# A two-layer hybrid mixer step: residual and norm with channels on partitions, and bf16 weight copies for the second group

**Profiler page.** One profiled execution on the slowest core, in us unless ns is written; L12 is line 12 of the kernel. 1 busy time (PEld: TensorE's weight loads), 2 busy tenths in 40 slices (PEclk: granted clock), 3 DMA queues, 4 the chain that ended last, 5 costly groups with the idle time before them and its releaser, 6 DMA issues.

```text
span 5948.6 us, 67164 instructions; the slowest of 8 cores (5902.1 to 5948.6 us)
## 1 busy us (share of the span) xinstructions
PE 5327.6 (90%) x24740; PEld 2451.6 (41%) x24740; DVE 2158.8 (36%) x3450; ACT 1592.5 (27%) x2927; POOL 492.9 (8%) x932
## 2 busy tenths in 40 slices
PE   5786898899999997999977868999999998789997
PEld 2333343444444443444443434444444444334443
DVE  0436435334222233442225363554322224354223
ACT  1336433111111123711132464421111112381111
POOL 1000000110000000011100000000000000001110
PEclk7779998999999997999989999999999999799998
DMA  9320354674445485588884202234444348489998
GB/s 183 69 49 1 56 94 71 100 115 80 77 74 83 72 198 88 88 137 157 151 197 86 49 1 40 46 64 70 79 75 84 69 89 204 88 188 147 153 152 191
DMA packets 175295, 597.33 MB, mean 100 GB/s; under 512 B 19760, under 2 KB 26288, under 8 KB 168184
## 3 DMA queue, kind: packets, MB, share of 16 engines
q0 software_dynamic: 133632, 479.26, 48.5%
q1 hardware_dynamic: 41344, 113.78, 6.2%
HBM read 1030.44 MB, written 41.71 MB: 180 GB/s over the span
## 4 chain that ended last, share of the span: by engine, by line
PE 79%; DVE 8%; ACT 4%; DMA 4%; issue 4%; SPq 0%; DVEq 0%; POOL 0%; ACTq 0%; POOLq 0%
PE psum L347 74%; DVE arena L1036 2%; DVE smax L1220 2%; DMA arena<-w_ada 2%; DMA arena<-scr 1%; DVE psum L1289 1%; PE psum L517 1%; ACT arena L877 1%; PE psum L518 1%; PE psum L528 1%; PE psum L369 1%; DVE arena L1247 1%; ACT arena L842 1%; PE psum L387 1%; DMA arena<-x 0%
## 5 line engine op out<-in xcount | busy, mean ns | idle before, releaser
L347 PE MATMUL psum<-arena 128*128 128x512 bf16 x21360 | 4734.4, 385 | 128.5 <-DVE arena L1036 32.8
L347 PEld LDWEIGHTS psum<-arena 128*128 128x128 bf16 x21360 | 2108.5, 99 | 2730.3 <-issue 339.3
L1036 DVE TENSOR_TENSOR arena<-psum,arena 128x512 f32<-128x512 f32 (+3 forms) x700 | 475.0, 679 | 2532.3 <-PE psum L347 2307.1
L716 ACT ACTIVATE arena<-psum 128x512 f32<-128x512 f32 (+2 forms) x794 | 462.8, 591 | 2457.0 <-PE psum L347 2424.1
L1036 DVE TENSOR_TENSOR arena<-arena 128x512 f32<-128x512 f32 (+10 forms) x862 | 592.9, 706 | 124.8 <-ACT arena L918 26.8
L705 POOL DMA_DIRECT2D arena<-w_in x600 | 317.6, 530 | 3005.5 <-PE psum L347 2562.0
L1289 DVE SCALAR_TENSOR_TENSOR psum<-arena,pv,psum 128x512 f32<-128x512 f32 x336 | 253.5, 755 | 236.1 <-PE psum L347 201.0
L517 PE MATMUL psum<-arena 128*128 128x512 bf16 (+1 forms) x448 | 172.0, 384 | 152.6 <-ACT arena L842 150.6
L1220 DVE TENSOR_REDUCE smax<-psum 128x1 f32<-128x1280 f32 (+1 forms) x192 | 216.2, 1128 | 181.5 <-PE psum L518 153.8
L842 ACT ACTIVATE arena<-psum,smax 128x1280 bf16<-128x1280 f32 (+1 forms) x192 | 200.1, 1042 | 148.8 <-DVE smax L1220 125.9
L877 ACT ACTIVATE arena<-identb,pv 128x128 bf16<-128x128 bf16 x768 | 227.3, 388 | 0.0
(11 more groups left out here) (96 smaller groups left out, 1512.5 us busy)
## 6 DMA issues: line engine op xcount, KB each, us to landing
arena<-w_in POOLq DMA_DIRECT2D x600, 512.0 KB, 7.1
arena<-w_bproj POOLq DMA_DIRECT2D x128, 512.0 KB, 6.9
arena<-w_ada POOLq DMA_DIRECT2D x96, 512.0 KB, 8.6
arena<-w_out POOLq DMA_DIRECT2D x64, 512.0 KB, 8.6
scr<-arena SPq DMA_DIRECT2D x96, 256.0 KB, 10.0
arena<-scr SPq DMA_DIRECT2D x24, 1024.0 KB, 15.1
arena<-x SPq DMA_DIRECT2D x12, 1024.0 KB, 12.4
arena<-x SPq DMA_DIRECT2D x48, 256.0 KB, 14.8
```

The costliest lines, as they stand in the source:

```text
L347: ins = t.matmul(out, lhsT=a, rhs=b, start=(i == 0), stop=(i == len(pairs) - 1))
L716: a.activation(out=out, in_=bk(bank_of[key], 0, n, parts), func=func, scale=scale).then_inc(*act_tile.up(done or key))
L1036: d.tensor_tensor(out=out, in0=x, in1=y, op=op).then_inc(*dve_tile.up(key))
```

**Timings so far.**

- median of 3 runs: 5935.2 us (5923.74 to 6050.31)
- profiled execution: 5949.68 us, span of its slowest core 5948.6 us
- TensorE busy: 5327.6 us, 90%
- VectorE / ScalarE / GpSimd busy: 36% / 27% / 8%
- mean granted TensorE clock, slowest core: 0.938
- HBM read / written by this core: 1030.44 / 41.71 MB

**Reference program.**

```python
for l in range(DEPTH):                                   # 2 layers, D_MODEL = 2048
    shift, scale, gate = split(silu(cond) @ w_ada[l] + b_ada[l], 3)
    h = rms_norm(y, norm_w[l]) * (1 + scale) + shift
    proj = h @ w_in[l]                                   # feeds branches A, B, C, D and the merge gates
    # A: latent attention from low-rank q (512) and kv (256), both with an RMS norm
    q = rms_norm(q_a, q_norm_w) @ w_qb
    c_kv = rms_norm(kv_a[..., :256], kv_norm_w)          # with k_pe: the new cache, an output for context
    y_a = softmax_attention(q, k, v) * silu(g_a)
    # B: gated conv 3, C: pooling, D: GLU, conv 31, LayerNorm, swish
    outs = einsum('blic,icd->blid', branches, w_bproj)
    merged = sum(sigmoid(merge_logits) * outs)
    y = y + gate * (merged @ w_out)
y_out = rms_norm(y, final_norm_w)
```

**Patch.** The host now hands over x, the cache and the outputs transposed, and the residual in HBM has channels on partitions. The norm's sum of squares is taken with squares on ScalarE, adds on VectorE and one float32 matmul with ones; the modulation is a per-partition scale and shift. The gate units of A are spread over the low-rank stage, the attention's order is changed, and the turning of modulation rows into columns comes after other work. While group 0 runs, every weight slot is stored to HBM as bf16, and group 1 loads that copy. Cut to its core:

```diff
 # pool_program (weights)
+            def copy_out(n):
+                wkey = worder[n]
+                if wkey[0] == "ada" or wkey[2] != 0:
+                    return
...
+                pool.wait_ge(w_in_slot[n % NW], wkey)
+                pool.h.dma_start(out=wcopy[l][place[(l, what)]][:, 0:size], in_=wslot(n)[:, 0:size]).then_inc(*w_copied[n % NW].up(wkey, 16))
...
                 if n >= NW:
+                    old = worder[n - NW]
                     pool.wait_ge(pe_tile, w_last[n - NW])
+                    if old[0] != "ada" and old[2] == 0:
+                        pool.wait_ge(w_copied[n % NW], old)
+                if wkey[0] != "ada" and wkey[2] == 1:
...
+                    src = wcopy[wkey[1]][place[what]][:, 0:size]
                 pool.h.dma_start(out=wslot(n)[:, 0:size], in_=src).then_inc(*w_in_slot[n % NW].up(wkey, 16))
+                if n >= 5:
+                    copy_out(n - 5)
 # TensorE, low rank
-            def rms_sum(l, g, name, nch, th):
...
-                group(bk(b), [(ones, sq_v(c)) for c in range(nch)], key)
+            def square_sum(src, made, key, freed):
+                pe.wait_ge(*made)
+                b = claim(key, act_tile, freed)
+                group(bk(b), [(ones, src)], key)
...
+                ga_units(0, f0)
+                for th in range(gs.NH):
+                    square_sum(sq_v(0) if th == 0 else sq_v(1), (dve_tile, (l, g, "qadd", th)), (l, g, "qsum", th), (l, g, "qrt", th))
+                for th in range(gs.NH):
+                    square_sum(ksq_v(th), (dve_tile, (l, g, "kadd", th)), (l, g, "ksum", th), (l, g, "krt", th))
+                ga_units(f0, f1)
...
+                        ga_units(*ga_share(gs, h * gs.NH + th))
...
-                for c in range(8):
-                    for th in range(gs.NH):
-                        proj(l, g, "ga", c, th, "act")
 # TensorE, attention
-                for i in range(n_it + 3):
-                    if 0 <= i - 3 < n_it:
-                        values(i - 3)
+                for i in range(n_it + 4):
+                    if i + 2 < n_it:
+                        scores(i + 2)
+                    if 0 <= i - 4 < n_it:
+                        values(i - 4)
                     if 0 <= i - 2 < n_it:
                         turn(i - 2)
-                    if i + 2 < n_it:
-                        scores(i + 2)
 # TensorE, output
-                        group(bk(b), [(mg_v(g, j, tt * 128, tt * 128 + 128), wslot(wl[j // 4]).rearrange("p (k m) -> p k m", k=4)[:, j % 4, :])
-                                      for j in range(16)], key)
+                        group(bk(b), [(wv[:, k, :], mg_v(g, k, th * 512, th * 512 + 512)) for k in range(16)], key)
 # ScalarE, norm of the next group (VectorE scales by the root before it)
+            def norm_apply(l, g, m):
+                k, th = m % 16, m // 16
+                act.wait_ge(dve_tile, (l, g, "nx", m))
+                a.activation(out=hT_v(g, k, th * 512, th * 512 + 512), in_=nx_v(l, g, m), func=AF.Identity,
+                             bias=shift_c(l, g, k), scale=scale_c(l, g, k)).then_inc(*act_tile.up((l, g, "na", m)))
 # VectorE, output
-                        tt_(yo_v(n), bk(bank_of[key]), gbc_v(cb * 512, cb * 512 + 512), ALU.mult, key)
...
-                        tt_(yo_v(n), yo_v(n), xres_v(r), ALU.add, (l, g, "yo", n))
+                    d.scalar_tensor_tensor(out=yo_v(l, g, n), in0=bk(bank_of[key]), scalar=gate_c(l, g, j), in1=xres_v(n), op0=ALU.mult, op1=ALU.add).then_inc(
+                        *dve_tile.up(key))
+                    if n >= 1:
+                        add_square(n - 1)
 # SyncE: loads of the norm and the residual, 128 rows of 2 KB each
+            def part(dram, k, th):
+                return dram[k * 128:(k + 1) * 128, th * 512:(th + 1) * 512]
```

More of the change, by code:

```diff
@@ L22 @@
 NBLK = _b
+NCOPY = NBLK + 58
 PAD = 16
@@ L113, in build_program @@
         cond_b = sb("cond_b", [128, 32], BF16)
-        modT = [sb(f"modT{l}", [128, 64]) for l in range(2)]
+        modT = [sb(f"modT{l}", [128, 96]) for l in range(2)]
+        baT = [sb(f"baT{l}", [128, 96]) for l in range(2)]
         amod = [sb(f"amod{l}", [128, 32]) for l in range(2)]
-        shiftT = [sb(f"shiftT{l}", [128, 32]) for l in range(2)]
+        fnwT = sb("fnwT", [128, 16])
         epsT = sb("epsT", [128, 1])
@@ L296, in ada_tick, with norm_pieces, ga_share, ga_parts @@
             return ADA_STEPS[n] if (l, g) == (0, 0) else None
[L298 to L307, removed]
+        ADA_FIRST = (0, 4, 1, 5, 2, 6, 3, 7)
+        def norm_pieces(nxt, n):
+            if nxt == (0, 1):
+                return (2 * (n - 20), 2 * (n - 20) + 1) if 20 <= n < 28 else ()
+            if nxt == (1, 0):
+                return (2 * n, 2 * n + 1)
+            return (n // 2,) if nxt == (1, 1) and n % 2 == 0 else ()
+        def ga_share(gs, m):
+            f0, f1, fn = ga_parts(gs)
+            steps = 8 * gs.NH
+            return f1 + (fn - f1) * m // steps, f1 + (fn - f1) * (m + 1) // steps
+        def ga_parts(gs):
+            return (4, 8, 16) if gs.GEN else (2, 5, 8)
         NEXT = {(0, 0): (0, 1), (0, 1): (1, 0), (1, 0): (1, 1), (1, 1): None}
@@ L371, in ada, with ada_turn, group_sums, ga_units @@
                     ins.then_inc(*pe_tile.up(key + (q,)))
[L372 to L388, removed]
-            def rms_sum(l, g, name, nch, th):
-                pe.wait_ge(act_tile, (l, g, name + "sq", nch - 1, th))
-                key = (l, g, name + "sum", th)
-                b = claim(key, act_tile, (l, g, name + "rt", th))
-                group(bk(b), [(ones, sq_v(c)) for c in range(nch)], key)
+            def ada_turn(la, nb, i):
+                key = ("adat", la, nb)
+                b = claim(key, dve_tile, key)
+                pe.wait_ge(dve_tile, ("ada", la, nb))
+                for j in range(4):
+                    ins = t.matmul(bk(b, j * 2, j * 2 + 2), lhsT=brow_v(i)[:, j * 128:(j + 1) * 128], rhs=ident2, start=True, stop=True)
+                ins.then_inc(*pe_tile.up(key))
+            def square_sum(src, made, key, freed):
+                pe.wait_ge(*made)
+                b = claim(key, act_tile, freed)
+                group(bk(b), [(ones, src)], key)
+            def group_sums(l, g):
+                for th in range(GS[g].NH):
+                    square_sum(os2_v(th), (dve_tile, (l, g, "os2", th)), (l, g, "rsum", th), (l, g, "rsq", th))
             def low_rank(l, g):
                 gs = GS[g]
+                f0, f1, fn = ga_parts(gs)
+                def ga_units(m0, m1):
+                    for m in range(m0, m1):
+                        proj(l, g, "ga", m // gs.NH, m % gs.NH, "act")
                 n = 0
@@ L445, in low_rank @@
[L445 to L463, removed]
@@ L464, in low_rank @@
[L464 to L472 removed]
+                pe.wait_ge(dve_tile, (l, g, "kb", 1, gs.NH - 1))
@@ L676, in output @@
-                while did < steps:
-                    if did >= 1:
-                        norm_back(*nxt, did - 1)
-                    did += 1
+                for j in range(16):
+                    w = wt(("wout", l, g, j))
+                    wv = wslot(w).rearrange("p (k m) -> p k m", k=16)
+                    for th in range(gs.NH):
+                        n = j * gs.NH + th
+                        key = (l, g, "o", n)
+                        b = claim(key, dve_tile, key)
+                        group(bk(b), [(wv[:, k, :], mg_v(g, k, th * 512, th * 512 + 512)) for k in range(16)], key)
+                        if nxt == (0, 1) and n == 18:
+                            square_sum(ns2_v(), (dve_tile, (0, 1, "ns2")), (0, 1, "nsum", 0), (0, 1, "nrt", 0))
+                    w_last[w] = key
@@ L681, in pe_program @@
             pe.wait_ge(act_tile, "cond")
-            pe.wait_ge(d_const[0], "cst")
-            pe.wait_ge(dve_tile, "identb")
-            for nb in range(8):
+            for k in range(6):
+                pe.wait_ge(d_const[k], "c")
+            for i, nb in enumerate(ADA_FIRST):
                 ada(0, nb)
-            for tt in range(GS[0].NT):
-                norm_back(0, 0, tt)
+                if i > 0:
+                    ada_turn(0, ADA_FIRST[i - 1], i - 1)
+                if i == 5:
+                    for th in range(2):
+                        square_sum(xs2_v(th), (dve_tile, (0, 0, "xs2", th)), (0, 0, "nsum", th), (0, 0, "nrt", th))
@@ L812, in low_rank @@
                         if h == 0 and k0 == 0:
-                            for tt in range(gs.NT):
-                                act.wait_ge(d_kvo[tt], (l, g))
+                            act.wait_ge(d_kvo[2], (l, g))
                         if alt(n) == "act":
@@ new lines, in output @@
+                if nxt:
+                    act_tile.at[nxt + ("hT",)] = act_tile.n
+            act.wait_ge(d_const[6], "c")
+            a.activation(out=cond_b[:], in_=cond_f[:], func=AF.Silu).then_inc(*act_tile.up("cond"))
```

(194 more changed lines are left out.)

773 lines of the change are left out of this document (320 added, 453 removed).

**After the run.** New time over old: 0.956, so faster.

The changed kernel takes 5675.5 us (median of 4 runs, 5653.5 to 6101.3) against 5930.8 us: ratio 0.956, 95% interval 0.950 to 0.962. It is faster by 4.4%; the forecast of 5500 us was too low by 175 us, and the time lies 15 us inside the upper end of its range.

A forecast was written before the change was run, and what follows sets the result against it. The prediction took TensorE to bound the kernel, busy 5327.6 of 5948.6 us. Its gains summed to 430 us, 5935 to 5505, giving a forecast of 5500 us with a range of 5330 to 5690.

The forecast's parts named there:

- The bound: Whole kernel: TensorE busy 5327.6 of 5948.6 us, so halving the second group's weight reads should save little by itself.
- 80 us for the sums: Low-rank norms: one matmul per float32 sum, behind gate units of A, leaves 80 us saved of 60.3 and 43.0.
- 70 for a filled stage and its clock: Low-rank stage: filling its gaps raises the clock, 40 us there and less in three other stages, 70 beyond the sums.
- The modulation rows, 50 us: Later blocks: turning modulation rows after other work removes their wait, 50 us of 65.3.
- The norm's transposes, 110 us: Norm: its transposes go, 67.9 us of work and 86.8 of waiting; part returns at the start, 110 kept.
- Attention, 90 us: Attention: scores ahead of values and one more step of distance take 90 us off the 150.6 us exponential wait.
- The end, 30 us: The end, 49 us with 7.9 of TensorE work, and the first group's final norm give 30 us.
- The way to the other side: First group: copies and 2 KB norm loads delay weights and hand-overs, attention gains fail, near 5900 us; within 2% had 0.05.

**Why the direction was right and the gain too large.**

The change made the kernel faster by 4.4% (5930.8 to 5675.5 us), and **the main cause is the low-rank stage**: in the medians of the eight cores its four passes took 631.5 us before and 478.5 after, 153 of the 277 us by which the median span of the two profiles fell. With the gate units of A put back to the end of that stage alone, the passes took 552.6 us and the shortest run 5727.3 against 5653.5. So the gates amid the low-rank steps are worth 74 us. The other 79 have no run that divides them. By the windows of core 1 some 38 are TensorE's own work (fewer float32 sums, no transposes of the key and value rows) and 37 are less standing, with the other projections now ahead of the sums.

The forecast added up six gains to 430 us. Each is judged here by the medians of the eight cores.

**The bound.** TensorE was said to be the bound, with no listed wait for a weight outside the first blocks, so the bf16 copies should save little. The result agrees: with the copies taken out the undisturbed cores took 5633 to 5662 us, with them 5632 to 5656, though HBM reads had fallen from 1030 to 807 MB. The reason given is only half of it. TensorE still lists no wait for a weight, but the copies act through other transfers: without them the three hand-overs were 23 us shorter, and branches D and B of the last group 32 us longer, where VectorE's wait for the first group's final-norm tiles grew from 27.0 to 56.6 us (core 2). That the two cancel is luck.

**Low rank, 80 us for the sums and 70 for a filled stage and its clock.** 150 us were forecast and 153 came. The 70 is borne out by the gates' 74; TensorE's clock in the first pass is now 0.99, from 0.90 to 0.92 on six cores and 0.80 on two, and the forecast had read one of the two. The 80 is partly luck. The row it was read from, 60.3 us of float32 sums and 43.0 of waiting, holds sums of branch D as well: the low-rank norms had 45.0 and 34.1, so that 80 was all there was, and the sums that remain there still take some 11 us. The transposes of the key and value rows, 26 us, were not in the forecast and went too.

**The modulation rows, 50 us.** Branches D and B of the first group lost 58 us. With eight rows turned at once as before, and nothing else changed, they gave back 70, with eight waits of 52.0 us in all. The turns at the start, which the forecast left as they were, now wait 77.6 us against 13.1, in a start that became shorter all the same.

**The norm's transposes, 110 us: the step that failed most.** The forecast took the time of these matmuls and of the waits before them, 154.7 us, and kept 110 as saved; what would come back it placed at the start, where all of x has to arrive. They are gone, yet the start became 19 us shorter and the three hand-overs, whose output stages hold the next group's norm, 26 us longer: nothing was saved. The error was to price them by their row without asking what else had to arrive at that moment. Two runs show it for the hand-overs. Without the stores of the weight copies they were 23 us shorter, and with the norm's input loads cut to 16 of 128 partitions 46 us shorter in the mean of the eight cores. So both kinds of transfer are part of what holds the hand-overs; how the rest divides stays open.

The window of the start splits at the landing of x, at 105.5 us:

```profile
105.50:166.40 60.90, 26.75 (x116) 14.26 (x116) 49.68 (x88) 24.59 (x36) 12.22 (x23) 0.69 0.97 175
```

The 16 tiles of x land some 4.7 us apart beside the modulation weights, at a DMA share of 1.00 (202 GB/s). Behind them VectorE works 49.7 of the remaining 60.9 us: adds of squares, reciprocals, scales. In the hand-over to the first group of layer 1, (1,0), VectorE's waits are these (us, times, longest):

```profile
DVE arena L1075 <- DMA arena<-scr: 62.3, 16, 29.3
DVE arena L1536 <- DMA arena<-x: 5.3, 2, 4.5
```

The first is for the norm's input loads. That stage took 111.2 us against 110.5 before, when ScalarE had waited 42.9 us there for the same data; with the loads cut short it took 91.7.

**Attention, 90 us for "scores ahead of values and one more step of distance".** 53 came (631.9 to 578.7), and the order was the wrong way round. TensorE's instructions stand in one order, and the scores wait for an exponential that frees their bank. Values behind them wait too, and ScalarE cannot copy the next block's first turned tile into the one buffer until the values have read it: 15 waits of 3.6 us in the first pass, where ScalarE had listed none for the values before the change. With the values put back ahead of the scores alone, the four passes fell by 76 us more, to 502.7 (four undisturbed cores), and the shortest run to 5583.6. The forecast's 90 was there to be had, and 129 in all; the order that it counted as the gain cost 76. What the extra step of distance gives by itself no run shows.

The Trainium skill, in Perfetto Trace Analysis, "Optimization Strategy", says that the same gap repeating over a stretch, on the engine that should be saturated, can mean too few buffers for the next tile. The trace agrees in part: the 15 equal waits stand at one shared buffer, but they are ScalarE's, and 23 of their 54.7 us went by order alone, with no buffer added.

**The end, 30 us.** 19 came in the last output and the end. **The way to the other side**, weights and hand-overs held up by the copies, came true in a small part: TensorE lists no wait for a weight outside the first blocks, but the copies cost the hand-overs the 23 us above.

The sum as measured, in medians: 153 for low rank, 58 for the rows, 53 for attention and 19 for the end, less 7 at the start and the hand-overs and 2 in the remaining stages, is 274 against the 430 forecast. Two terms make most of the difference, 117 at the transposes and 37 at attention.

**What to carry to other kernels.**

Work that is taken off TensorE is saved only where nothing else arrives as late; before a row's busy time and wait are counted as gain, ask which transfer or VectorE chain ends just behind them. In the low-rank stage, filling a chain of small dependent steps with independent matmuls paid twice, in gaps and in clock. In an in-order queue, put the instruction that frees a buffer ahead of one that waits for something else: here it was the values ahead of the scores in attention, and that swap alone was worth 70 us, a quarter of what the whole change gained. Before a stage's time is read off one core, compare the others: two of eight had the low-rank stage of the kernel before some 20 us longer than the rest.

**What was not expected of the hardware.**

The clock followed the order of instructions. In the attention of the smaller group (0,1) the mean granted clock was 0.52, before the change and after it, close to the lower level of 1.2 GHz for the whole stage, where TensorE after the change stood 20.1 of 52.3 us in short waits. With the values ahead of the scores it stood 12.0 of 37.5 us and the clock was 0.85, with the same matmuls: 32.25 us of work became 25.54.

Loads of 512 KB into SBUF landed in 4.2 us from the bf16 copies and in 10.1 us from float32 weights (medians; the latter beside the copies' stores, and in 7.1 us before the change, without them). TensorE had listed no wait for weights of the layers either way, so the shorter landing by itself bought it nothing. A row of modulation that was turned at once cost more than its wait: eight rows had 52.0 us of waits, and the two branches grew by 70 us, with the clock at 0.93 in place of 0.98.
